# A hybrid attention and pooling layer on eight cores: a new front, a written-out end, and stores one step later in SP's list

## The edit

- Tiles 6 to 9 are taken in front of the first score, between the q groups; k 1, v 1 and one q group of segment 1 are there too. The main loop starts with that done, from tile 10.
- Weight pieces 6 to 9 get places of their own in the gate buffers `G` (`EARLY = 10`), so the slots' first rounds go to x tiles 0 to 9. SP issues B's two DMAs and these pieces at the token `xs` 3.
- The squares of tiles 1, 3 and 5 go from ACT to DVE. They write to `P` as scratch.
- Three small loads (`mrow` twice, `ps`) move from SP's queue, at cast 6, to ACT's, ahead of its first activation.
- An output half waits for each piece of `w_out` as it comes to it, and no output half is put before all 8 pieces are.
- Each store with its slot's next load becomes a token `st`, put one step after `rs`, behind that step's `dt`. From pair 56 on `of` is put a step later.
- The end is written out by hand; halves of tile 14 are split into `oi` (first 4 matmuls) and `oh` (last 4), with `pv` and `pt` between.
- CASTS and RESERVE differ.

```diff
@@ make_order, the front
-    put(("q", 0, 0), ("q", 0, 1))
+    put(("q", 0, 0))
     tile(5)
-    put(("q", 0, 2), ("bias",), ("q", 0, 3), ("xt", 5))
+    put(("xq", 6), ("xr", 6), ("q", 0, 1), ("xt", 5), ("xs", 6), ("xq", 7), ("xr", 7), ("q", 0, 2), ("xt", 6), ("xs", 7))
+    put(("xq", 8), ("xr", 8), ("q", 0, 3), ("xt", 7), ("k", 1), ("xs", 8), ("xq", 9), ("xr", 9), ("bias",), ("v", 1), ("xt", 8), ("xs", 9))
+    put(("q", 1, 0), ("xt", 9))
-    todo = [("k", 1), ("v", 1)] + groups()
-    x_next, x_scale, x_turn = 6, [], []
+    todo = [t for t in groups() if t not in placed]
+    x_next, x_scale, x_turn = 10, [], []
@@ ready, kind "oh"
-            return placed.get(("ot", s), mark) < mark and ...
+            return not wouts and placed.get(("ot", s), mark) < mark and ...
@@ finish, and the loop
-        put(*[("of", t) for t in fresh])
         put(*[("rs", t) for t in norms])
+        left.extend(norms)
         norms[:] = fresh
+        if i < LATE_OF:
+            put(*[("of", t) for t in fresh])
+        else:
+            late.extend(("of", t) for t in fresh)
...
         put(*soon)
         soon.clear()
+        if i < 63:
+            put(*late)
+            late.clear()
...
         if i:
             put(("pt" if pairs[i - 1] in PE_TURNED else "dt",) + pairs[i - 1])
+        put(*[("st", t) for t in left])
+        left.clear()
@@ the end
-    last = [[("pv",) + pairs[-2]], [("pt",) + pairs[-1]], [("pv",) + pairs[-1], ("on", 15)], [("ot", 15)]]
-    while todo or sums or norms:
-        ...
+    put(*late)
+    put(*[("sr", t) for t in sums])
+    put(("oi", 14, 0), ("oh", 14, 0), ("pv", 15, 2))
+    put(*[("of", t) for t in sums])
+    put(("pt", 15, 3), ("oi", 14, 1), ("pv", 15, 3), ("on", 15), ("oh", 14, 1))
+    put(*[("rs", t) for t in norms + sums])
+    put(*[("st", t) for t in left + norms + sums])
+    put(("ot", 15), ("sr", 14), ("oh", 15, 0), ("of", 14), ("oh", 15, 1), ("rs", 14), ("st", 14), ("sr", 15), ("of", 15), ("rs", 15), ("st", 15))
@@
-CASTS = (0, 1, 1, 2, 1)
-RESERVE = 3
+CASTS = (1, 1, 2, 2, 1)
+RESERVE = 2
+LATE_OF = 56
+XQ_DVE = (1, 3, 5)
+B_AT = 3
+U_AT = 3
-EARLY = 6
+EARLY = 10
@@ sp_program
-            if tok in LOAD_NO:
+            if tok[0] == "st":
+                i = LOAD_NO["rs", tok[1]]
+                if i + NSLOT < len(LOADS):
+                    for name, n in slot_freed(LOADS[i]):
+                        sp.wait_ge(sig[name], n)
+                    load(i + NSLOT)
+                store(tok[1])
+            elif tok in LOAD_NO and tok[0] != "rs":
...
+                if tok == ("xs", B_AT):
+                    sp.wait_ge(sig["scr"], 16)
+                    (the two DMAs of B)
+                if tok == ("xs", U_AT):
+                    for i in range(6, EARLY):
+                        load_w_in(i, early[i], f"lw{i}")
@@ pe_program, "oi" and "oh"
-                    pe.wait_ge(sig["pool_wout"], 8)
...
+                for ek in range(4 if second else 0, 4 if kind == "oi" else 8):
+                    if t == 0 and half == 0:
+                        pe.wait_ge(sig["pool_wout"], ek + 1)
@@ act_program, ahead of the first activation
+        act.dma_start(out=mrow[:, 0, :], in_=...).then_inc(sig["ld_small"], 16)
+        act.dma_start(out=mrow[:, 1, :], in_=...).then_inc(sig["ld_small"], 16)
+        act.dma_start(out=ps[:], in_=ps_d[:, :]).then_inc(sig["ld_small"], 16)
@@ dve_program
+            if kind == "xq" and XQ_BY[tok[1]] == "dve":
+                ...
+                dve.tensor_tensor_reduce(out=sqd, in0=slot(("xs", e)), in1=slot(("xs", e)), scale=1.0 / D, scalar=0.0,
+                                         op0=ALU.mult, op1=ALU.add, accum_out=ms[:, e:e + 1]).then_inc(sig["dve_sq"], 1)
```

70 lines of the change are left out of this document (35 added, 35 removed).

## The program it belongs to

```python
h = rmsnorm(x, pre_norm_g)
proj = einsum('bsd,de->bse', h, w_in)            # D_IN = 2304 columns
q, k, v, g_a, u_p, g_p = split(proj)             # 512, 128, 128, 512, 512, 512
a = banded_attention(q, k, v, rel_bias, sink) * silu(g_a)   # 8 heads of 64, 2 kv heads, |i-j| <= 128
p = multiscale_pool(u_p, pool_w, pool_scale) * silu(g_p)    # means over windows 2/4/8/16 minus the token
mixed = einsum('bse,ed->bsd', concat([a, p]), w_out)
x = x + rmsnorm(mixed, post_norm_g)
```

## Baseline

| what | value |
|---|---|
| time, median of 3 runs | 322.93 us (322.51 to 325.11) |
| the profiled execution | 323.96 us |
| its slowest core's span (core 0) | 322.2 us |
| spans of the eight cores | 314.2 to 322.2 us |
| PE busy | 262.2 us, 81% |
| DVE, ACT, POOL busy | 180.3, 176.0, 147.0 us |
| chain that ended last | PE 59%, issue 10%, POOL 8%, DMA 7%, DVE 6%, ACT 5% |

### Its profile

The page is one execution under the profiler, slowest core; times in us unless marked ns, Lnnn a source line. Parts: engine busy times, 40 slices in busy tenths (PEclk is TensorE's granted clock), DMA queues, the critical chain, the costliest instruction groups (busy, mean ns, idle before and its releaser), DMA issues.

```text
span 322.2 us, 7359 instructions; the slowest of 8 cores (314.2 to 322.2 us)
## 1 busy us (share of the span) xinstructions
PE 262.2 (81%) x1938; PEld 137.0 (43%) x1970; DVE 180.3 (56%) x450; ACT 176.0 (55%) x453; POOL 147.0 (46%) x202
## 2 busy tenths in 40 slices
PE   0475986169999993998799998989999999977871
PEld 0134343125644441344356755555454444432530
DVE  0250066333547784384775775777665577764654
ACT  3534366236676653376566635957557675643420
POOL 2361133170266748249550374883315673334353
PEclk9998796569999997799999999999999999997998
DMA  5799925952335978217998164499879328553123
GB/s 172 246 330 259 305 71 106 339 180 71 127 133 167 260 212 191 85 29 210 214 241 213 27 165 90 119 253 226 128 193 176 66 39 210 131 106 133 47 83 130
DMA packets 55050, 52.22 MB, mean 162 GB/s; under 512 B 40506, under 2 KB 43068, under 8 KB 55012
## 3 DMA queue, kind: packets, MB, share of 16 engines
q1 hardware_dynamic: 54608, 51.68, 61.6%
q10 hardware_dynamic: 404, 0.09, 0.2%
HBM read 33.92 MB, written 8.40 MB: 131 GB/s over the span
## 4 chain that ended last, share of the span: by engine, by line
PE 59%; issue 10%; POOL 8%; DMA 7%; DVE 6%; ACT 5%; SPq 1%; ACTq 1%; DVEq 0%; POOLq 0%
PE ring L645 26%; PE ring L722 13%; PE sS L669 4%; PE ob L692 4%; DMA sb_slots<-x_ext 3%; PE ring L624 3%; PE ring L633 3%; DMA sb_upT<-onehot 2%; DMA sb_PT<-sb_P 2%; POOL sb_rstd L938 2%; ACT sb_P L795 2%; POOL sb_os L1039 1%; POOL sb_xb L955 1%; PE ring L614 1%; PE ring L679 1%
## 5 line engine op out<-in xcount | busy, mean ns | idle before, releaser
L645 PE MATMUL ring<-sb_hT,sb_Win_b 128*128 128x512 bf16 (+4 forms) x625 | 121.3, 343 | 13.6 <-DVE sb_hT L824 9.1
L795 ACT ACTIVATE sb_P<-sb_sc,sb_nm 128x385 bf16<-128x385 f32 x128 | 77.8, 609 | 53.4 <-DVE sb_nm L858 42.7
L858 DVE CUSTOM_DVE_ANT_0 sb_sc<-sS,sb_B 128x385 f32<-128x385 f32 x128 | 66.3, 555 | 64.9 <-PE sS L669 52.1
L645 PEld LDWEIGHTS ring<-sb_hT,sb_Win_b 128*128 128x128 bf16 x640 | 56.6, 99 | 60.9 <-issue 18.2
L722 PE MATMUL ring<-sb_Wout_b,sb_G 128*128 128x512 bf16 x244 | 61.2, 394 | 12.1 <-POOL sb_Wout_b L950 5.3
L1039 POOL TENSOR_TENSOR sb_os<-sb_os,sb_slots 128x1024 f32<-128x1024 f32 (+1 forms) x16 | 35.5, 2221 | 15.3 <-DVE sb_os L907 15.3
L722 PEld LDWEIGHTS ring<-sb_Wout_b,sb_G 128*128 128x128 bf16 x256 | 24.3, 101 | 38.3 <-issue 15.7
L801 ACT ACTIVATE sb_junk<-ring 128x512 bf16<-128x512 f32 x32 | 18.9, 592 | 28.0 <-PE ring L722 28.0
L1006 POOL TENSOR_TENSOR sb_ta<-sb_upT 128x527 f32<-128x527 f32 x16 | 17.0, 1063 | 31.5 <-DVE sb_upT L839 13.7
L817 DVE TENSOR_SCALAR sb_xb<-sb_slots,sb_rstd 128x1024 bf16<-128x1024 f32 x10 | 9.2, 924 | 35.6 <-POOL sb_rstd L938 34.5
L907 DVE SCALAR_TENSOR_TENSOR sb_os<-ring,sb_rstd,sb_gpost 128x512 f32<-128x512 f32 x32 | 22.5, 745 | 10.0 <-POOL sb_rstd L944 9.9
(11 more groups left out here) (80 smaller groups left out, 301.1 us busy)
## 6 DMA issues: line engine op xcount, KB each, us to landing
sb_slots<-x_ext SPq DMA_DIRECT2D x34, 512.0 KB, 4.9
y<-sb_os SPq DMA_DIRECT2D x14, 512.0 KB, 5.0
sb_slots<-w_in SPq DMA_DIRECT2D x12, 512.0 KB, 9.2
sb_slots<-w_out SPq DMA_DIRECT2D x8, 512.0 KB, 3.9
sb_Wout_b<-w_in SPq DMA_DIRECT2D x4, 512.0 KB, 13.8
sb_B<-tab_scr SPq DMA_DIRECT2D x2, 768.0 KB, 14.1
sb_os<-w_in SPq DMA_DIRECT2D x2, 512.0 KB, 12.7
y<-sb_os SPq DMA_DIRECT2D x4, 256.0 KB, 2.1
```

The costliest lines, as they stand in the source:

```text
L645: m = pe.matmul(bank(tok)[:, off:off + m_], lhsT=Win_b[:, dk, wcol:wcol + 128], rhs=hT[:, dk, col:col + m_], start=(dk == 0), stop=(dk == 7))
L795: act.activation(out=P[:, (n - 1) % 3, 31 + 385 * g:416 + 385 * g], in_=sc[:, g, :], func=AF.Exp, bias=nm[:, g:g + 1], scale=-1.0, accum_o ...
L858: dve.tensor_tensor_reduce(out=sc[:, g, :], in0=sS[:, g, 0:385], in1=B[:, 4 * g + c, ::-1], scale=-1.0, scalar=3e38, op0=ALU.add, op1=ALU. ...
```

## A guess before measuring

PE was taken as the bound from 215 to 280 us, with idle holes elsewhere. Terms of 1.5 - 13 - 6 - 0.5 - 1 = -19 gave 303.9 us from the median, plus 1 for other cores: 305 us, range 299 to 314.

## Timing with the edit

Faster: a run takes 3.3% less time than it did.

The changed kernel took 313.11 us (median of 4 runs, 312.23 to 315.05) beside 324.02 us for the kernel before on the same chip: a ratio of 0.967, 95% interval 0.960 to 0.974; the medians are 10.9 us apart. The prediction was 305.0 us, 299 to 314. The time lies in the range, close to its upper end, and the sum was 8 us too hopeful. It lies outside 299 to 309, the forecast's own case, in the part of the range that two rivals put there, and neither of them happened: that the range holds it is luck.

What follows compares the result with a forecast made beforehand.

Steps and rivals of the forecast that it cites:

- the forecast's own case: Whole kernel: the summed terms hold, 299 to 309 us; 61 in 100.
- two rivals: Front gives only half, 311.5 us, 17 in 100; stall at `w_out` stays, 311 us, 8 in 100.
- Small loads and squares: Before the first q group: loads delay ACT's first square, tile 3's chain ends last; +1.5 us, between 0 and +3.
- contention with POOL: Tile 5's square on DVE: shutting out with POOL's casts could add up to 2.1 us; nothing was added.
- The front: 42 to 100 us: work ahead of the scores removes PE's idle time and half clock; -13 us, between -6 and -15.5.
- no PE idle over 2 us between 35 and 100: Sign that the forecast holds: PE has no longer idle time in that stretch.
- The end: Last pair's scores to the end 2.4 us shorter, late pairs lack projections; -1 us, between -3.5 and +3.
- `w_out`: 120 to 130 us: first output projection's stall and half clock go; -6 us, between 0 and -7.1.
- Stores: Stores behind the next transposing DMA: little of ACT's waiting reaches PE; -0.5 us, between -3 and +3.5.
- the pairs' chain as bound: Main loop: steps keep 4.10 us each, so work put ahead takes nothing off; 330 us, 4 in 100.
- the front gives half: Tiles 6 to 9 or the weights are late and 6.5 us come back; 311.5 us, 17 in 100.
- a longer end: Named only within the rival of no change within 1%, together with the first two rivals; 4 in 100.

Runs made afterwards that it cites:

- `w_out` run: Kernel before, with only the output projection put behind all of `w_out` and waiting for its pieces in turn: 321.98 us, ratio 0.990.
- old front: Changed kernel with the order of the kernel before up to its first pair and casts as before: 316.10 us, ratio 0.975.
- even spread: Changed kernel with 1.4 instead of 1.6 groups of projection per pair from pair 32 on: 306.40 us, ratio 0.944.
- fillers: Changed kernel with 30 matmuls more, results never read, put in PE's idle time at the end: 309.27 us, ratio 0.953.

## Afterwards

### Why the prediction was right, and where it was wrong

The prediction had the direction, the parts that gain and nearly their size up to pair (13, 3). It missed the end, by more than the bound that it had set. The time came into the range by the room left for two rivals that did not happen.

**Small loads and squares: +1.5 us.** ACT's first square began at 7.99 us, 1.5 later than in the earlier trace rows and not 2.4: I had priced the three issues at 2.4 us by those of SP. DVE's square took 1.22 us, between the bounds. k 0 began at 22.02, as written. Then undoing it gave 0.7 us back at k 0 and nothing in the total. The contention with POOL that I weighed for tile 5 did not come: that square, too, took 1.22 us, and POOL waited for it (4.24 us of idle time ended by DVE, timeline of POOL), so there was nothing to shut out.

**The front: -13 us.** The term was right at its place and wrong in the sum. First scores at 49.39 us (forecast: near 50), no idle time over 2 us from 35 to 66, clock 1.00 from 42 on. At pair (13, 3) core 0 is 9.2 us earlier than before (257.98 against 267.18) with six groups fewer left to do, another 10.4 us: 19.6 us ahead, where the prediction's terms up to there make 13 + 6 + 0.5 - 1.5 = 18. Between cores that start alike (`w_out` run core 7, old front core 3, changed kernel core 0) this is 4.5 us by the `w_out` edit, 8.1 by what the run with the old front keeps of the change, and 7.0 by the new order. Core 0 ends only 11.2 us ahead. What failed is the step from "what goes is the waiting" to the total, as if time won in the front stays won: 8.4 us of it were lost again behind pair (13, 3).

On the way there is one loss inside those 19.6 us. In 66 to 100 us PE waits for the gate weights' casts, 2.8 us of idle time more than before, which I had excluded by "no PE idle over 2 us between 35 and 100". Clock 1.00 from 45 us on holds for core 0 until the end begins; five of the eight cores have 0.95 in this stretch.

**The end: -1 us.** This is the mis-sized term. I saw that pairs (14, 2) to (15, 0) "have no projection left beside them", and -1 with 2.4 us less from the written end leaves +1.4 us for that. I took neither the pairs from (13, 3) on, nor the clock. Against those 19.6 us the term measures +8.4, not -1, and lies outside its bounds of -3.5 and +3, which have no part for the lower clock. On core 0 the last pair's scores came 12.9 us earlier (16.6 forecast: 18 less the 1.4), and the rest took 1.7 us more (2.4 less forecast). The runs put sizes on the parts: on this schedule the written end is worth 9.4 us against the end of before, on the old front nothing of it is seen; and the list that runs dry, with the clock that follows it, costs 7.6 us by the even spread, of which the fillers alone return 4.7. With an even rate the total is 306.4 us, 1.4 above what was forecast.

**`w_out`: -6 us.** The stall went as described, and the first group took 2.01 us. But alone it is worth 3 us (2 to 4 by its interval). DVE's copies of the output projections, and what they release, came to be waited for next: 2.27 us at 131.98 in the changed kernel, 3.35 at 150.56 in the run with this edit alone, with a clock below 1.00 around it. That these waits are the whole of the missing 3 us is not shown. The bound of 0 to -7.1 held it; the value that I took assumed that no other wait was close behind.

**Stores: -0.5 us.** Right: no difference can be measured. ACT's waits for the transposing DMAs went from 9.6 us to none in the table, on an engine that had time to spare.

**The loop** from first to last scores took 238.1 us (287.52 - 49.39), forecast 233.8, and under the 242 that would have spoken for the pairs' chain as bound.

**One reading of the rows** was weaker than written. I took core 1's shorter span in the earlier trace rows for the price of its smaller holes. But core 1 had its first scores at 39.37 us, 2.6 us ahead of core 0 in the earlier trace rows and ahead of both holes, so at most 5.4 of the 8.0 us can be theirs:

```profile
39.37 0.33 PE L669 MATMUL sS<-sb_kT,sb_qT 64*128 64x384 bf16 x1
```

**The rivals.** The rival "the front gives half" had the time nearly right, 311.5, for a cause that did not happen: the front gave what was forecast, and the end took much of it. In the list of rivals, "a longer end" stands only with no change at all, at 4 in 100.

### What to carry to other kernels

When work is pulled ahead of a loop that fills its gaps from a list, re-balance the rate at which the list is used, and count what is left beside the last iterations: here the front did more groups ahead at an unchanged rate, and most of what it won came back as a hole at the end. Price idle time of the matmul engine near the end with what follows it, since here 16 us of idle time in the last 51 came with 20 us at half clock. And judge a removed wait by the engine that sets the pace: 11 us less waiting on ACT were worth nothing, while five groups of matmuls moved into PE's own idle time at the end were worth 7.6 us. And compare cores that start alike, or the start will pass for the effect of an edit: it made 4.0 of the 8.8 us that core 0 seemed to win by the even rate.
